# Depthwise convolution taps: five channel groups summed on VectorE in PSUM, two on TensorE, one shared by ScalarE and GpSimd

## The chip, the cores and the metric

The kernel runs on one core of a Trainium2 chip. The metric is the device time of one execution in microseconds (us). A core has five engines with queues of their own: TensorE (PE, matmuls into PSUM; its weight loads are shown as PEld), VectorE (DVE), ScalarE (ACT), GpSimd (POOL) and SyncE (SP, which issues most DMAs here). They meet through semaphores only.

## The reference, cut to what matters

Two layers; the first mixes tokens by a convolution module, the second by attention, and both end with an expert-retrieval mixer. The change lies in the convolution module alone, for 256 tokens and 1024 channels:

```python
h = x @ w_in + b_in
a, gate = jnp.split(h, 2, axis=-1)
h = a * jax.nn.sigmoid(gate)
h = lax.conv_general_dilated(h, w_dw[:, None, :], window_strides=(1,),
        padding=[(CONV_WIDTH - 1, 0)], feature_group_count=D_MODEL, ...) + b_dw   # 31 taps
h = jax.nn.silu(layer_norm(h, ln_g, ln_b))
return h @ w_out + b_out
```

The convolution is depthwise: each channel is the sum of 31 shifted copies of itself, each times one weight of that channel.

## The kernel before, in words

Channels lie on the 128 partitions, so the 1024 channels are eight groups (chunks 0 to 7) of 128 channels by 256 tokens, in fp32.

**The input projection.** TensorE makes 16 blocks (`project("conv_in")`, L379), value and gate of chunk 0, value and gate of chunk 1, and so on. Each weight block comes by DMA, ScalarE makes its rounded "high" part (L667), GpSimd its "low" rest (`make_low`, L321, a 128x1024 subtraction of two SBUF tiles), and three matmuls per 128 rows use the two. GpSimd makes 19 such lows, the 16 of this projection and the first three of the next weights. ScalarE empties each block from PSUM (L733) and raises `emptied`.

**The gated inputs.** `glu(k)` on VectorE waits until both blocks of chunk k are emptied and multiplies them into `padded[:, k]`, which has 30 zeros ahead of the 256 tokens (L1169). It raises `glu_ok`.

**The taps.** Chunks 0, 1 and then 5, 6, 7 are summed on VectorE (`DVE_CHUNKS`): one TENSOR_SCALAR for the first tap (L1184) and 30 SCALAR_TENSOR_TENSORs (L1188, sum = shifted input times tap + sum) per chunk. Inputs, taps and sums all lie in SBUF; in the trace all of them carry the name `big`. The instructions of the chunks of a group alternate. After each the engine waits until the one before it is done (`step_before`). Chunks 2, 3, 4 are summed on TensorE (`PE_CHUNKS`): for each tap ScalarE makes a diagonal matrix of the weights (`diagonal`, L718), and a matmul by it adds the shifted input into a PSUM bank of `y` (L466, two records of the trace each). ScalarE makes two diagonals after each projection block and the remaining 61 behind the last one, and copies the three finished sums out of PSUM (L742). The gated inputs of chunks 2, 3, 4 are made inside the first VectorE group, ahead of its tap 26.

**Behind the taps.** TensorE adds the eight chunks over all channels (`chunk_sum`, a matmul by ones into `work[:, 3]`, L460), in the order 0, 1, 2, 3, 4, 5, 6, 7, each waiting for its own chunk. VectorE takes the mean from it (L1198), subtracts it from all chunks (L1200), ScalarE squares (L747), TensorE adds again, and the normalised and activated result is the operand of the output projection (`combine_all("conv_out")`, L403). Nothing behind the mean can start before the last of the eight chunk sums. The order of each engine's work is the order in which its block of the program is written.

Of the kernel before, what the change touches and what calls it, by code (L numbers as in the profile page):

```python
# [10 lines left out]
ACT = mybir.ActivationFunctionType  # L11
ALU = mybir.AluOpType
# [4 lines left out]
T = 256  # L17
HALVES = T // P
KD = D // P
# [5 lines left out]
TAPS = 31  # L25
PAD = TAPS - 1
ROW = PAD + T + 2

PE_CHUNKS = (2, 3, 4)
DVE_CHUNKS = ((0, 1), (5, 6, 7))  # L30

HEADS = 8
NOPE, ROPE = 128, 64
# [25 lines left out]
DIAGONALS = 2  # L59
# [22 lines left out]
C_BIN, C_BDW, C_LNG, C_LNB, C_TAPS = 0, 2 * KD, 3 * KD, 4 * KD, 5 * KD  # L82
# [18 lines left out]
def program(nc, x_rows, x_cols, positions, conv_par, mla_par, ln_par, keys, w_uq, w_uk, w_uv,  # L101
            blocks, out):
    with ExitStack() as ctx:
# [3 lines left out]
        def sem(name):  # L107
            return ctx.enter_context(nc.semaphore(name))
# [20 lines left out]
        y = ctx.enter_context(nc.psum_tensor("y", [P, 4, 512], F32))  # L129

        def room(slot, width, dtype=None):

            flat = big[:].rearrange("p b t -> p (b t)")[:, slot * T:slot * T + width]
            return flat if dtype is None else flat.bitcast(dtype)
# [3 lines left out]
        conv_p = room(8, CONV_COLS)  # L138
        value = room(44, KD * T).rearrange("p (k t) -> p k t", k=KD)
        value_gate = room(52, KD * T).rearrange("p (k t) -> p k t", k=KD)  # L140
        padded = room(14, KD * ROW).rearrange("p (k t) -> p k t", k=KD)
        conv = room(24, KD * T).rearrange("p (k t) -> p k t", k=KD)
        squares = room(32, KD * T).rearrange("p (k t) -> p k t", k=KD)
        diagonals = room(60, len(PE_CHUNKS) * TAPS * P).rearrange("p (c w n) -> p c w n", w=TAPS, n=P)
        mean_c, var_c, std_c, rstd_c = (room(40 + n, T) for n in range(4))


# [80 lines left out]
        glu_ok = sem("glu_made")  # L228
        conv_done = sem("conv_done")
        diag_ok = sem("diagonals_made")  # L230
        pe_conv = sem("conv_on_tensor_engine")
        pe_conv_ok = sem("conv_on_tensor_engine_copied")
        stat_mm = sem("column_sums_made")
# [40 lines left out]

        def batches_before(layer):
            return layer * BATCHES

        def spread_gates(b):

# [44 lines left out]
        @block.gpsimd  # L324
        def _(pool):
            def low_stage(a, b):
                for c in range(a, b):
                    make_low(pool, nc.gpsimd, c)

            nc.gpsimd.iota(iota[:], [[1, P]], base=0, channel_multiplier=0,  # L330
                           allow_small_or_imprecise_dtypes=True).then_inc(consts, 1)
            nc.gpsimd.memset(ident[:], 0.0).then_inc(pool_fill, 1)
            nc.gpsimd.memset(ones[:], 1.0).then_inc(consts, 1)
            nc.gpsimd.memset(padded[:, :, 0:PAD], 0.0).then_inc(consts, 1)
            pool.wait_ge(pool_fill, 1)
            nc.gpsimd.affine_select(out=ident[:], in_=ident[:], compare_op=ALU.not_equal, fill=1.0,
                                    base=0, pattern=[[-1, P]], channel_multiplier=1).then_inc(consts, 1)
            low_stage(0, FIRST["conv_out"] + RING)

            for layer in range(DEPTH):  # L340
                low_stage(FIRST[f"wq{layer}"], FIRST[f"wq{layer}"] + RING)

                u0 = FIRST[f"u{layer}"]
                low_stage(u0 + RING, u0 + PICK_LOWS[0])
                low_stage(u0 + PICK_LOWS[1], u0 + EARLY + 4)
                if layer == 0:
                    low_stage(FIRST["mla_in"], end_of["mla_in"])
                    nc.gpsimd.memset(mask, 0.0).then_inc(pool_fill, 1)
                    nc.gpsimd.memset(room(108, 4 * 2 * T), 0.0).then_inc(consts, 1)
                    pool.wait_ge(pool_fill, 2)  # L350

                    nc.gpsimd.memset(mask[0:CHUNK, CHUNK:P], MASKED).then_inc(consts, 1)
                    nc.gpsimd.memset(mask[0:CHUNK, 3 * P - CHUNK:3 * P], MASKED).then_inc(consts, 1)
                    low_stage(FIRST["mla_out"], end_of["mla_out"])
# [3 lines left out]
        def _(pe):  # L358
# [108 lines left out]
                                          start=(w == 0), stop=(w == TAPS - 1))  # L467
                mm.then_inc(pe_conv, 1)
            by_vector = [k for chunks in DVE_CHUNKS for k in chunks]
            order = by_vector[:2] + list(PE_CHUNKS) + by_vector[2:]  # L470
            for n, k in enumerate(order):
                if k in PE_CHUNKS:
                    pe.wait_ge(pe_conv_ok, PE_CHUNKS.index(k) + 1)
                else:
                    pe.wait_ge(conv_done, by_vector.index(k) + 1)
                mm = chunk_sum(0, conv, k, n)
# [177 lines left out]
        def _(act):  # L654
# [59 lines left out]
            def diagonal(n):  # L714

                c, w = n // TAPS, n % TAPS
                at = C_TAPS + PE_CHUNKS[c] * TAPS + w
                A(diagonals[:, c, w, :], ident[:], ACT.Identity,  # L718
                  scale=conv_p[:, at:at + 1]).then_inc(diag_ok, 1)


            for t in range(2 * KD):
# [12 lines left out]
                make_high(t + RING)  # L735
                for n in range(DIAGONALS * t, DIAGONALS * (t + 1)):
                    diagonal(n)
            for n in range(DIAGONALS * 2 * KD, len(PE_CHUNKS) * TAPS):
                diagonal(n)
            for c, k in enumerate(PE_CHUNKS):  # L740
                act.wait_ge(pe_conv, c + 1)
                A(conv[:, k, :], y[:, c, 0:T], ACT.Identity,  # L742
# [165 lines left out]
        def _(dve):  # L908
# [254 lines left out]
            dve.wait_ge(consts, 4)  # L1163
            V.tensor_copy(iota16[:], iota[:])
            dve.wait_ge(conv_par_in, 16)
            tap = lambda k, w: conv_p[:, C_TAPS + k * TAPS + w:C_TAPS + k * TAPS + w + 1]
            def glu(k):
                dve.wait_ge(emptied, 2 * k + 2)
                V.tensor_tensor(padded[:, k, PAD:PAD + T], value[:, k, :], value_gate[:, k, :],  # L1169
                                ALU.mult).then_inc(glu_ok, 1)  # L1170
            for chunks in DVE_CHUNKS:
                for k in chunks:
                    glu(k)

                for w in range(TAPS):
                    if chunks == DVE_CHUNKS[0] and w == TAPS - 5:
                        for k in PE_CHUNKS:
                            glu(k)
                    for k in chunks:
                        if w == TAPS - 1:  # L1180
                            dve.wait_ge(v_step, count[0])
                        if w == 0:
                            dve.wait_ge(glu_ok, k + 1)
                            ins = V.tensor_scalar(conv[:, k, :], padded[:, k, 0:T], tap(k, 0),  # L1184
                                                  conv_p[:, C_BDW + k:C_BDW + k + 1],
                                                  ALU.mult, ALU.add)
                        else:
                            ins = V.scalar_tensor_tensor(conv[:, k, :], padded[:, k, w:w + T],  # L1188
                                                         tap(k, w), conv[:, k, :],
                                                         ALU.mult, ALU.add)  # L1190
                        if w < TAPS - 1:
                            step_before(ins)
                        else:
                            ins.then_inc(conv_done, 1)

            dve.wait_ge(pe_conv_ok, len(PE_CHUNKS))
            dve.wait_ge(stat_mm, 1)
            step(V.tensor_scalar(mean_c, work[:, 3, 0:T], 1.0 / D, None, ALU.mult))  # L1198
            for k in range(KD):
# [240 lines left out]
```

## Time and profile before

| what | value |
|---|---|
| time, median of 3 runs | 1947.51 us (1946.43 to 1947.70) |
| the profiled execution's own time | 1947.65 us |
| its span | 1945.5 us |
| busy over the span: PE, DVE, ACT, POOL | 95%, 68%, 47%, 14% |
| first column sum of the convolution (L460) ends | 121.2 us after the span's start |

The busy shares are means over stages with different limits. The change lies in the first 122 us; what stands behind starts from the mean of the convolution and takes its own time. In rows of the trace, times are us from the span's start.

### The profile page before, as it was taken

The numbers are of one execution on the slowest core, as the hardware profiler recorded it, in microseconds if no ns is written. First come the engines' busy times: TensorE is split into PE (matmuls) and PEld (weight loads), VectorE is DVE, ScalarE is ACT, GpSimd is POOL, SyncE is SP. The second block draws the span as 40 slices with busy tenths as digits, with TensorE's granted clock in tenths as the row PEclk, the third lists the DMA queues.
The fourth block names the chain that finished last, engine by engine and source line by source line (L and its number), as shares of the span: only waits on it lengthen the run. The fifth ranks groups of instructions, "written<-read, shape, count | busy, mean of one in ns | idle before, by whom it ended". The sixth has DMA issues, their size and how long they took to land.

```text
span 1945.5 us, 31829 instructions
## 1 busy us (share of the span) xinstructions
PE 1851.2 (95%) x12456; PEld 1694.5 (87%) x12456; DVE 1332.4 (68%) x2392; ACT 923.6 (47%) x1588; POOL 278.6 (14%) x123
## 2 busy tenths in 40 slices
PE   7688999999999999999979899999999999999997
PEld 7677999999999888888867699999999998888886
DVE  5975595888975566666684547948889556666666
ACT  6533544454444555555542345444544445555553
POOL 7201285100000000000050305560000000000000
PEclk9898999999999999999989899999999999999999
DMA  7204565555555666666660245565555566666664
GB/s 251 66 27 130 153 184 171 155 163 152 159 167 179 212 194 194 194 193 192 195 218 27 67 151 152 164 178 158 161 156 162 172 203 191 194 194 194 195 194 131
DMA packets 87844, 320.60 MB, mean 165 GB/s; under 512 B 9872, under 2 KB 10384, under 8 KB 87568
## 3 DMA queue, kind: packets, MB, share of 16 engines
q1 hardware_dynamic: 84672, 307.94, 52.0%
q10 hardware_dynamic: 3024, 10.62, 1.6%
q8 instruction: 100, 1.64, 0.3%
q14 instruction: 48, 0.39, 0.1%
HBM read 317.48 MB, written 1.05 MB: 164 GB/s over the span
## 4 chain that ended last, share of the span: by engine, by line
PE 90%; DVE 7%; issue 1%; ACT 1%; DMA 0%; POOL 0%; DVEq 0%; SPq 0%; ACTq 0%
PE work L379 43%; PE y L403 37%; PE y L620 3%; PE y L466 2%; PE work L507 1%; PE y L593 1%; DVE x L949 1%; DVE x L956 1%; DVE low L321 1%; PE work L521 1%; DVE big L1240 1%; DVE big L1036 0%; PE work L460 0%; DVE x L942 0%; PE y L557 0%
## 5 line engine op out<-in xcount | busy, mean ns | idle before, releaser
L667 ACT ACTIVATE high<-raw 128x1024 fp32r<-128x1024 f32 x583 | 613.8, 1054 | 487.0 <-PE work L379 441.5
L321 DVE TENSOR_TENSOR low<-raw,high 128x1024 fp32r<-128x1024 f32 x473 | 579.7, 1226 | 308.6 <-ACT high L667 307.6
L379 PE MATMUL work<-xT_high,high 128*128 128x256 f32 x2488 | 714.9, 287 | 16.6 <-POOL low L321 9.9
L379 PE MATMUL work<-xT_low,high 128*128 128x256 f32 x2488 | 706.9, 284 | 0.0
L379 PE MATMUL work<-xT_high,low 128*128 128x256 f32 x2488 | 706.5, 284 | 0.0
L379 PEld LDWEIGHTS work<-xT_high,high 128*128 128x128 f32 x2488 | 480.5, 193 | 20.1 <-POOL low L321 10.1
L379 PEld LDWEIGHTS work<-xT_low,high 128*128 128x128 f32 x2488 | 480.8, 193 | 0.0
L379 PEld LDWEIGHTS work<-xT_high,low 128*128 128x128 f32 x2488 | 480.3, 193 | 0.0
L321 POOL TENSOR_TENSOR low<-raw,high 128x1024 fp32r<-128x1024 f32 x110 | 275.2, 2508 | 1027.1 <-ACT high L667 1026.9
L403 PE MATMUL y<-high,xT_high 128*128 128x512 f32 x1088 | 338.1, 392 | 6.5 <-DVE xT_low L1211 5.2
L403 PE MATMUL y<-low,xT_high 128*128 128x512 f32 x1088 | 336.0, 390 | 0.0
L403 PE MATMUL y<-high,xT_low 128*128 128x512 f32 x1088 | 335.8, 390 | 0.0
L888 ACT ACTIVATE xT_high<-big 128x256 fp32r<-128x256 f32 x256 | 107.2, 420 | 338.8 <-PE y L403 338.8
L403 PEld LDWEIGHTS y<-high,xT_high 128*128 128x128 f32 x1088 | 204.7, 189 | 50.2 <-issue 7.2
L403 PEld LDWEIGHTS y<-low,xT_high 128*128 128x128 f32 x1088 | 205.0, 188 | 42.9
L403 PEld LDWEIGHTS y<-high,xT_low 128*128 128x128 f32 x1088 | 204.8, 188 | 42.8
L1146 DVE TENSOR_TENSOR xT_low<-big,xT_high 128x256 fp32r<-128x256 f32 x256 | 108.6, 425 | 137.2 <-ACT xT_high L888 137.2
L1080 DVE TENSOR_TENSOR aux<-aux,gate 128x1024 f16<-128x1024 f16 x128 | 86.5, 717 | 0.1
L1188 DVE SCALAR_TENSOR_TENSOR big<-big 128x256 f32<-128x256 f32 x150 | 85.6, 653 | 0.2
L1070 DVE TENSOR_TENSOR aux<-iota,index 128x2048 f16<-128x2048 f16 x64 | 77.9, 1217 | 0.1
L620 PE MATMUL y<-aux 128*128 128x128 f16 x1024 | 68.3, 220 | 5.4 <-DVE aux L1080 5.4
L620 PEld LDWEIGHTS y<-aux 128*128 128x128 f16 x1024 | 57.4, 98 | 8.4 <-DVE aux L1080 5.8
(158 smaller groups left out, 1039.7 us busy)
## 6 DMA issues: line engine op xcount, KB each, us to landing
raw<-u SPq DMA_DIRECT2D x256, 512.0 KB, 3.6
raw<-v SPq DMA_DIRECT2D x256, 512.0 KB, 4.2
raw<-wq SPq DMA_DIRECT2D x32, 512.0 KB, 3.7
raw<-conv_in SPq DMA_DIRECT2D x16, 512.0 KB, 4.5
aux<-ln_par ACTq DMA_DIRECT2D x9, 512.0 KB, 5.6
raw<-conv_out SPq DMA_DIRECT2D x8, 512.0 KB, 3.6
raw<-mla_out SPq DMA_DIRECT2D x8, 512.0 KB, 5.3
raw<-mla_in SPq DMA_DIRECT2D x7, 512.0 KB, 4.3
```

Of the source, the lines that this page charges most:

```text
L321: ops.tensor_tensor(low[:, slot, :], raw[:, slot, :], high[:, slot, :].bitcast(F32), ALU.subtract).then_inc(low_made[slot], 1)
L379: mm = nc.tensor.matmul(work[:, bank, 0:T], w[:, s, cols], m[:, k, :], start=(k == 0 and n == 0), stop=(k == KD - 1 and n == 2))
L403: mm = nc.tensor.matmul(y[:, 2 * h + m, :], a[:, a_slot, rows], v[:, s, m * 512:(m + 1) * 512], start=(start and n == 0), stop=(stop and n ...
L466: mm = nc.tensor.matmul(y[:, c, 0:T], diagonals[:, c, w, :], padded[:, k, w:w + T], start=(w == 0), stop=(w == TAPS - 1))
L507: mm = nc.tensor.matmul(work[:, j % 4, 0:T], w[:, k, :], latent_n[:, k0 + k, :], start=(k == 0), stop=(k == chunks - 1))
L620: mm = nc.tensor.matmul(y[:, 2 * q + t // 4, cols], onehots[:, q, 2, token], onehots[:, q, part, token], start=(part == 0), stop=(part == 1))
L667: A(high[:, slot, :], raw[:, slot, :], ACT.Copy).then_inc(high_made, 1)
L888: A(xT_high[:, c % RING, :], big[:, c - v0, :], ACT.Copy).then_inc(a_high, 1)
L1070: step(V.tensor_tensor(in_pairs(onehots[:, q, 1:3].rearrange("p q n -> p (q n)")), each.rearrange("p t (n d) -> p t n d", d=2), index2[:, ...
L1080: ins = V.tensor_tensor(in_pairs(onehots[:, q, part]), in_pairs(onehots[:, q, 1]), gate2[:, b, part].unsqueeze(2).to_broadcast([P, BATCH, ...
L1146: V.tensor_tensor(xT_low[:, c % RING, :], big[:, c - v0, :], xT_high[:, c % RING, :].bitcast(F32), ALU.subtract).then_inc(a_low, 1)
L1188: ins = V.scalar_tensor_tensor(conv[:, k, :], padded[:, k, w:w + T], tap(k, w), conv[:, k, :], ALU.mult, ALU.add)
```

## The change

Chunks 0, 1 and then 2, 3, 4 are now VectorE's, and their running sums lie in PSUM (banks 2 and 3 of `y`) until the last tap, which writes to SBUF. Chunks 5 and 6 are TensorE's. Chunk 7 is made by two engines: ScalarE multiplies the shifted input by each tap into one of six SBUF buffers (31 products), and GpSimd adds the products into two running sums, by even and odd taps, and these into one another (30 additions of 128x256). The gated inputs of chunks 5, 6, 7 are made inside the second VectorE group, ahead of its taps 3, 6 and 11. ScalarE's 30 remaining diagonals alternate with the products, and both stand behind a wait for the gated input of chunk 7. TensorE's column sums are taken in the order 0, 1, 5, 6, 2, 3, 4, 7.

```diff
-PE_CHUNKS = (2, 3, 4)
-DVE_CHUNKS = ((0, 1), (5, 6, 7))
+PE_CHUNKS = (5, 6)
+DVE_CHUNKS = ((0, 1), (2, 3, 4))
+POOL_CHUNK = 7
+PRODUCTS = 6
+GLU_AT = {3: 5, 6: 6, 11: 7}
...
+        products = room(0, PRODUCTS * T).rearrange("p (s t) -> p s t", t=T)
+        pool_sums = room(40, 2 * T).rearrange("p (s t) -> p s t", s=2)
...
             low_stage(0, FIRST["conv_out"] + RING)
+
+            for w in range(2, TAPS):
+                pool.wait_ge(product_ok, w + 1)
+                total, product = pool_sums[:, w % 2, :], products[:, w % PRODUCTS, :]
+                if w >= 4:
+                    pool.wait_ge(pool_step, w - 3)
+                nc.gpsimd.tensor_tensor(total, products[:, w - 2, :] if w < 4 else total, product,
+                                        ALU.add).then_inc(pool_step, 1)
+            pool.wait_ge(pool_step, TAPS - 2)
+            nc.gpsimd.tensor_tensor(conv[:, POOL_CHUNK, :], pool_sums[:, 0, :], pool_sums[:, 1, :],
+                                    ALU.add).then_inc(pool_conv, 1)
...
-            order = by_vector[:2] + list(PE_CHUNKS) + by_vector[2:]
+            order = by_vector[:2] + list(PE_CHUNKS) + by_vector[2:] + [POOL_CHUNK]
             for n, k in enumerate(order):
-                if k in PE_CHUNKS:
+                if k == POOL_CHUNK:
+                    pe.wait_ge(pool_conv, 1)
+                elif k in PE_CHUNKS:
...
-            for n in range(DIAGONALS * 2 * KD, len(PE_CHUNKS) * TAPS):
-                diagonal(n)
+            act.wait_ge(glu_ok, POOL_CHUNK + 1)
+            for w in range(TAPS):
+                if w >= PRODUCTS:
+                    act.wait_ge(pool_step, 1 if w == PRODUCTS else max(2, w - PRODUCTS - 1))
+                bias = conv_p[:, C_BDW + POOL_CHUNK:C_BDW + POOL_CHUNK + 1] if w == 0 else 0.0
+                A(products[:, w % PRODUCTS, :], padded[:, POOL_CHUNK, w:w + T], ACT.Identity,
+                  bias=bias, scale=tap(POOL_CHUNK, w)).then_inc(product_ok, 1)
+                n = DIAGONALS * 2 * KD + w
+                if n < len(PE_CHUNKS) * TAPS:
+                    diagonal(n)
...
-            for chunks in DVE_CHUNKS:
+            for g, chunks in enumerate(DVE_CHUNKS):
                 for k in chunks:
                     glu(k)
 
+                sums = [y[:, 2 + (n // 2 + g) % 2, n % 2 * T:(n % 2 + 1) * T] for n in range(len(chunks))]
                 for w in range(TAPS):
-                    if chunks == DVE_CHUNKS[0] and w == TAPS - 5:
-                        for k in PE_CHUNKS:
-                            glu(k)
-                    for k in chunks:
-                        if w == TAPS - 1:
-                            dve.wait_ge(v_step, count[0])
+                    if g == 1 and w in GLU_AT:
+                        glu(GLU_AT[w])
+                    for k, total in zip(chunks, sums):
...
-                            ins = V.tensor_scalar(conv[:, k, :], padded[:, k, 0:T], tap(k, 0),
+                            ins = V.tensor_scalar(total, padded[:, k, 0:T], tap(k, 0),
...
-                            ins = V.scalar_tensor_tensor(conv[:, k, :], padded[:, k, w:w + T],
-                                                         tap(k, w), conv[:, k, :],
+                            ins = V.scalar_tensor_tensor(conv[:, k, :] if w == TAPS - 1 else total,
+                                                         padded[:, k, w:w + T], tap(k, w), total,
                                                          ALU.mult, ALU.add)
...
+            dve.wait_ge(pool_conv, 1)
```

VectorE's order of the taps before, from the gated inputs of chunks 0 and 1 to the last tap (L1169 is `glu`, L1184 the first tap of a chunk, L1188 the others; `big` is SBUF):

```order
L1169 TENSOR_TENSOR big<-big 128x256 x2
L1184 TENSOR_SCALAR big<-big 128x256 x2
L1188 SCALAR_TENSOR_TENSOR big<-big 128x256 x50
L1169 TENSOR_TENSOR big<-big 128x256 x3
L1188 SCALAR_TENSOR_TENSOR big<-big 128x256 x10
L1169 TENSOR_TENSOR big<-big 128x256 x3
L1184 TENSOR_SCALAR big<-big 128x256 x3
L1188 SCALAR_TENSOR_TENSOR big<-big 128x256 x90
```

The same engine and place in the changed kernel, from the end of the first group (L1201 is now `glu`, L1214 and L1218 the taps, `y` is PSUM):

```order
L1218 SCALAR_TENSOR_TENSOR y<-big,y 128x256 x58
L1218 SCALAR_TENSOR_TENSOR big<-big,y 128x256 x2
L1201 TENSOR_TENSOR big<-big 128x256 x3
L1214 TENSOR_SCALAR y<-big 128x256 x3
L1218 SCALAR_TENSOR_TENSOR y<-big,y 128x256 x6
L1201 TENSOR_TENSOR big<-big 128x256
L1218 SCALAR_TENSOR_TENSOR y<-big,y 128x256 x9
L1201 TENSOR_TENSOR big<-big 128x256
L1218 SCALAR_TENSOR_TENSOR y<-big,y 128x256 x15
L1201 TENSOR_TENSOR big<-big 128x256
L1218 SCALAR_TENSOR_TENSOR y<-big,y 128x256 x57
L1218 SCALAR_TENSOR_TENSOR big<-big,y 128x256 x3
```

VectorE still has 150 such taps and 8 gated inputs. The second operand and the result of the taps are now in PSUM, and the gated inputs that TensorE, ScalarE and GpSimd wait for (the single L1201 rows) stand 6, 15 and 30 taps into the second group; the first of TensorE's stood 50 taps into the first.

ScalarE before, from the last projection block (L733 empties it, L667 makes a high, L718 are diagonals) to the copies of TensorE's sums (L742) and the squares (L747):

```order
L733 ACTIVATE big<-work,big 128x256
L667 ACTIVATE high<-raw 128x1024
L718 ACTIVATE big<-ident,big 128x128 x63
L742 ACTIVATE big<-y,big 128x256 x3
L744 DMA big<-keys 128x256
L747 ACTIVATE big<-big 128x256 x8
```

ScalarE now, the last of the 31 products (L768) and 30 diagonals (L743) that stand there, and what follows (L775 copies TensorE's sums, L780 squares):

```order
L768 ACTIVATE big<-big 128x256
L743 ACTIVATE big<-ident,big 128x128
L768 ACTIVATE big<-big 128x256
L743 ACTIVATE big<-ident,big 128x128
L768 ACTIVATE big<-big 128x256
L775 ACTIVATE big<-y,big 128x256 x2
L777 DMA big<-keys 128x256
L780 ACTIVATE big<-big 128x256 x8
```

The run of diagonals that followed the last projection block at once is replaced by an alternation of products and diagonals, the first of which waits for the gated input of chunk 7.

## Rows read from the trace of the kernel before

**Rows 1.** The chain of waits, 0 to 135 us: start, length, what.

```profile
9.90 48.80 PE work L379 x384
58.70 15.58 issue
74.28 43.43 PE y L466 x186
117.71 3.47 PE work L460 x16
```

**Rows 2.** VectorE in order of time: start, length, engine, line, operation, tiles, count.

```profile
24.69 0.81 DVE L1169 TENSOR_TENSOR big<-big 128x256 f32<-128x256 f32 x1 [4.85 <-ACT big L733]
25.42 2.82 DVE L1184 TENSOR_SCALAR big<-big 128x256 f32<-128x256 f32 x2
...
73.77 1.08 DVE L1169 TENSOR_TENSOR big<-big 128x256 f32<-128x256 f32 x3
...
80.89 35.91 DVE L1188 SCALAR_TENSOR_TENSOR big<-big 128x256 f32<-128x256 f32 x90
121.28 0.42 DVE L1198 TENSOR_SCALAR big<-work 128x256 f32<-128x256 f32 x1 [4.47 <-PE work L460]
```

**Rows 3.** L1188 from 29 to 62 and 81 to 116.5 us: ns min/median/max.

```profile
L1188 DVE SCALAR_TENSOR_TENSOR big<-big x22: 472/2575/2685, 28.6 to 60.6; 128x256 f32<-128x256 f32 x22
...
L1188 DVE SCALAR_TENSOR_TENSOR big<-big x90: 477/489/491, 80.9 to 116.3; 128x256 f32<-128x256 f32 x90
```

**Rows 4.** GpSimd in order of time, at the projection's end and at 155 us.

```profile
51.60 2.54 POOL L321 TENSOR_TENSOR low<-raw,high 128x1024 fp32r<-128x1024 f32 x1 [0.41 <-ACT high L667]
...
57.37 2.64 POOL L321 TENSOR_TENSOR low<-raw,high 128x1024 fp32r<-128x1024 f32 x1 [0.27 <-ACT high L667]
...
155.53 7.95 POOL L321 TENSOR_TENSOR low<-raw,high 128x1024 fp32r<-128x1024 f32 x3 [92.65 <-ACT high L667]
```

**Rows 5.** VectorE in order of time, 155 to 165 us (y is PSUM).

```profile
155.69 3.27 DVE L956 SCALAR_TENSOR_TENSOR x<-x,stats,aux 128x1024 f32<-128x1024 f32 x1
158.88 1.21 DVE L940 TENSOR_TENSOR x<-x,y 128x1024 f32<-128x1024 f32 x1
...
161.76 2.80 DVE L949 SCALAR_TENSOR_TENSOR x<-x,stats,aux 128x1024 f32<-128x1024 f32 x1
```

**Rows 6.** Groups of instructions by form, whole span: busy us, mean ns of one.

```profile
L848 ACT ACTIVATE big<-work 128x256 f32<-128x256 f32 x80 | 29.4, 367 | 0.0
L1101 DVE TENSOR_TENSOR big<-work,big 128x256 f32<-128x256 f32 x52 | 21.4, 418 | 5.2 <-ACT work L854 5.2
L854 ACT ACTIVATE work<-work 128x256 f32<-128x256 f32 x52 | 19.1, 367 | 0.0
```

**Rows 7.** ScalarE in order of time, behind the last projection block.

```profile
60.06 18.54 ACT L718 ACTIVATE big<-ident,big 128x128 f32<-128x128 f32 x63
```

**Rows 8.** Groups by form, ScalarE, 256 and 512 columns.

```profile
L842 ACT ACTIVATE big<-y 128x512 f32<-128x512 f32 x16 | 9.5, 595 | 3.9 <-PE y L593 3.9
L756 ACT ACTIVATE big<-big 128x256 f32<-128x256 f32 x8 | 4.7, 596 | 0.8 <-DVE big L1208 0.8
L747 ACT ACTIVATE big<-big 128x256 f32<-128x256 f32 x8 | 2.8, 418 | 4.0 <-DVE big L1200 4.0
L780 ACT ACTIVATE big<-work 128x256 f32<-128x256 f32 x7 | 2.7, 379 | 10.4 <-PE work L379 10.4
```

**Rows 9.** Groups by form, GpSimd, 0 to 140 us.

```profile
L321 POOL TENSOR_TENSOR low<-raw,high 128x1024 fp32r<-128x1024 f32 x19 | 47.0, 2478 | 14.0 <-ACT high L667 13.8
L334 POOL MEMSET big<- 128x240 f32 x1 | 0.3, 299 | 0.0
L332 POOL MEMSET ident<- 128x128 f32 x1 | 0.2, 205 | 0.0
```

**Rows 10.** TensorE by stretches: length, busy us (records), granted clock, DMA share, GB/s.

```profile
74.00:80.00 6.00, 5.71 (x14) 0.50 0.00 1
82.00:117.00 35.00, 35.00 (x164) 1.00 0.00 0
```

More of the change, by code:

```diff
@@ L230, in program @@
         diag_ok = sem("diagonals_made")
+        product_ok = sem("tap_products_made")
+        pool_step = sem("pool_step")
+        pool_conv = sem("conv_on_pool")
         pe_conv = sem("conv_on_tensor_engine")
@@ L276, in batches_before, with tap @@
             return layer * BATCHES
+        def tap(k, w):
+            at = C_TAPS + k * TAPS + w
+            return conv_p[:, at:at + 1]
         def spread_gates(b):
@@ L1165, in _ @@
             dve.wait_ge(conv_par_in, 16)
-            tap = lambda k, w: conv_p[:, C_TAPS + k * TAPS + w:C_TAPS + k * TAPS + w + 1]
             def glu(k):
@@ L1194, in _ @@
                             ins.then_inc(conv_done, 1)
+                    if w == TAPS - 2:
+                        dve.wait_ge(v_step, count[0])
             dve.wait_ge(pe_conv_ok, len(PE_CHUNKS))
+            dve.wait_ge(pool_conv, 1)
             dve.wait_ge(stat_mm, 1)
```

## The prediction, written before the changed kernel was run

> **What bounds the kernel now.** I read the chain of waits first. TensorE projects from 9.90 to 58.70 us, then the chain holds 15.58 us of nothing, then 43.43 us of tap matmuls, then all eight column sums in 3.47 us, ending at 121.2 [rows 1]. The matmuls begin late because the gated input of their first chunk (the three GLUs at 73.77) stands behind 50 taps in VectorE's queue [rows 2]. VectorE's own taps end at 80.89 + 35.91 = 116.8, and it then idles 4.47 us for TensorE's sum [rows 2]. So the stage has two nearly equal ends, and both follow from how slowly VectorE's first group goes.
>
> Why it is slow stands in the durations of one tap. From 81 us on one takes 489 ns, and 90 of them take 35.91 us, a pitch of (35.91 - 0.49)/89 = 0.398 us. Between 29 and 62 us the median is 2575 ns [rows 2, 3]. That is the time of one GpSimd low, 2.5 to 2.6 us [rows 4]: VectorE waits each time until a GpSimd instruction has ended.
>
> Which operands make it wait is shown behind the convolution, while GpSimd makes three lows from 155.53 to 163.48 [rows 4]. The two instructions with two SBUF tensors of 1024 columns took 3.27 and 2.80 us. Between them a third of the same size, which takes one operand from PSUM (x and y), took 1.21 us [rows 5]. On this reading an operand in PSUM frees VectorE of GpSimd.
>
> **The change part by part.**
>
> *The taps in PSUM.* VectorE keeps 150 taps and 10 other instructions here; what changes is their pace in the first group. The unknown is the price of a sum that is read from and written to PSUM. Reading: an addition of 256 columns with one PSUM operand takes 418 ns, and the three GLUs, all SBUF, take 1.08 us together, about 0.33 apart and 0.42 for the last [rows 2, 6]; no difference. Writing: VectorE does not write PSUM in this trace. ScalarE's does, in place in one bank, and costs 367 ns, as into SBUF [rows 6]. So one end of the price is 0.398 us, the other a bank that reads and writes in turns. For that I double the part of an instruction that goes with its columns: (1.21 - 0.42)/768 is 1.03 ns a column, 0.26 us for 256 [rows 5, 6], giving 0.66 us. I take 0.398, by ScalarE's row.
>
> First group: its two first taps were held to 28.2 us (25.42 + 2.82) [rows 2]. 60 taps x 0.398 = 23.9, so it ends at 52.1.
>
> Then three GLUs and three first taps, all reading SBUF, meet the lows that begin at 51.60 and about 54.5 and 57.37 [rows 4]. The lower end is no meeting, 6 x 0.33 = 2.0, to 54.1. The upper is that each low lets two through, as it did the taps (22 in 32 us, with lows 2.9 us apart [rows 3, 4]): the last pair waits for 57.37 + 2.64 = 60.0, and the second group's other taps begin at 60.4. The first taps read one SBUF tensor and now write PSUM, which no row shows; the row next to them, the two at 25.42, was held. I take 60.4.
>
> The Trainium skill, "VectorE: DVE Perf Modes", section "Mode 2×_2P", has the holding form of such an instruction need SBUF at both of its ports. By that rule the three first taps would not be held, and the forecast would be some 2 us lower; rows 2 hold only the SBUF form.
>
> Second group: 30 taps and three single GLUs, 11.9 + 1.0 = 12.9, put the gated input of chunk 7 at 73.3; the other 60 taps take 23.9, so VectorE ends at 97.2. One more low follows that of 57.37 at the same distance and is over by 63, so these GLUs meet at most its end.
>
> *TensorE.* It has 62 tap records for 186. The first chunk's GLU is done at 60.4 + 6 x 0.398 + 0.33 = 63.1. At full clock a record takes 35.00/164 = 0.213 us, at half clock 5.71/14 = 0.41 [rows 10]. Chunk 5 is through by 76.3, or by about 79.5 if TensorE has to run its first 6 us at half clock as it did from 74.28. Chunk 6 is then paced by ScalarE's diagonals.
>
> *ScalarE* now waits from 60 to 73.3, where it had made 63 diagonals in 18.54 us, 0.293 each [rows 7]. Then 31 products and 30 diagonals alternate. A product has 128 columns more than a diagonal: (595 - 379)/256 = 0.84 ns a column [rows 8], so 0.293 + 0.11 = 0.40. Bounds from forms of 256 columns are 0.34 (eight squares in 2.8 us) and 0.60 (the scaled Silu, alone) [rows 8], 10.5 to 18.6 us for all 31. I take 31 x 0.40 + 30 x 0.293 = 21.2, to 94.5. Behind it wait the copies of TensorE's two sums, done at about 95.5 (0.38 to 0.6 us a copy by [rows 8]). It adds no length to the path as long as VectorE ends at 97.
>
> *GpSimd* adds 30 times. No row shows 256 columns. Nearest: 1024 in 2478 ns. Two memsets give a fixed part of 0.1 us (299 and 205 ns at 240 and 128 columns) [rows 9], so (2.48 - 0.1)/4 + 0.1 = 0.70 us; bounds are 0.62 (a fourth) and 2.48 (no shrinking). It gets a product every 0.40 + 0.293 = 0.69 us, starts at about 75.2 with the third, and is done near 75.2 + 30 x 0.70 = 96.2. Beside the others, hence nothing, up to a length of about 0.75.
>
> *The column sums.* One record takes 3.47/16 = 0.217 us, a chunk 0.43 [rows 1]. Those of 0, 1, 5, 6 run from 95.5 to 97.2; those of 2, 3, 4 can follow at 97.2 and end at 98.5; chunk 7's ends at 99.0. Before, all eight ended at 121.2. What stands behind them is unchanged and starts earlier by **22.2 us**. The chain through VectorE decides it; TensorE, ScalarE and GpSimd end within 2 us ahead of it.
>
> The sum is made in the profiled execution: 1947.65 us, of which 1945.5 are span; it lies 0.14 above the median of the runs. 1947.65 - 22.2 = 1925.4.
>
> **The rivals.**
>
> *A sum in PSUM costs more.* For: no VectorE row writes PSUM. Against: rows 6 on both sides of the operation. Each extra 10 ns is 1.5 us over 150 taps. From 0.147 us more a tap (22.2/150) it is slower than before; at the upper end of 0.66 it is 150 x 0.26 = 39 - 22 = 17 slower, 1965.
>
> The Trainium skill, "VectorE: DVE Perf Modes", section on the TRN2 errata, gives 120 cycles of fixed cost for a PSUM source against 58 for SBUF. As a mechanism of this kernel that is about 0.065 us on each of 150 taps, 9.7 us, and 1935. Rows 6 (418 ns with a PSUM operand) speak against it.
>
> *VectorE is still held* (the side on which it is slower). If the SBUF operand alone suffices to be held by GpSimd, the first group goes as before. By 63.2 us VectorE has done 23 taps of it (22 from 28.6 on [rows 3] and one before); the other 37 take it to 77.9, and with 2.0 and 12.9 us as above chunk 7's input comes at 92.8. From 94.7 GpSimd adds without pause, and each addition lets one tap through: 30 times 0.70 and about 0.2 of the tap (bounds 0 and 0.4), to 122; the 25 taps then left go to 132, the sums to 134: 13 us later than 121.2, 1960.5. It decides as soon as a tap lasts as long as the GpSimd instruction beside it. Against it: 1.21 us between 3.27 and 2.80 [rows 5].
>
> *GpSimd becomes the end.* At 1.0 us an addition it ends at 105.3, the sums at 105.9: 15 us gained, 1932. From (120.7 - 75.2)/30 = 1.5 us it is slower than before.
>
> *TensorE falls to its lower clock* in chunk 6, where it works some two thirds of the time (0.43 of 0.69 us). In the trace it stood at half clock after the pause of 15.58 us [rows 1, 10]. Then 31 taps x 0.82 from about 79.5 end at 105, and 16 sum records of 0.41 at about 112: 9 us gained, 1938.
>
> **How the numbers follow.** The forecast, 1925.4, has a chance of 0.74; its own range is 1921 to 1929 (first taps not held, -2; products or waits dearer by 10%, +2; a pause of TensorE that costs clock behind the sums, +-2). Dearer PSUM has 0.10, 0.07 for its small form (1935) and 0.03 for the one that is slower. Still held, 0.05. GpSimd the end, 0.05, of which 0.01 slower. Lower clock, 0.04. No effect that can be told, 0.02. Faster by over 0.2% (3.9 us, about what a measurement can tell from no change): 0.74 + 0.07 + 0.04 + 0.04 = 0.89; slower 0.03 + 0.05 + 0.01 = 0.09; within, 0.02. For 8 in 10 the range runs from 1920 to 1937.
>
> **What would show it.** Right: the first group's 60 taps at about 0.4 us apart while GpSimd makes lows, ending near 52; chunk 7's GLU near 73; products and diagonals about 0.69 a pair; GpSimd additions of 0.7; the last column sum near 99, after which the rows repeat before, 22 us earlier. Wrong: taps of 2.5 us before 60, a tap pitch over 0.45 from 64 on, or a wait of the last column sum for GpSimd or for the copy of chunk 6.

## The result and the profile after

The changed kernel takes 1919.47 us (median of 4 runs, 1918.9 to 1920.47), the kernel before 1946.97 beside it (4 runs, 1945.38 to 1947.7). The ratio is 0.986, 95% interval 0.9843 to 0.9878: 27.5 us faster where 22.2 were forecast. The profiled execution took 1918.9 us, its span 1917.0, 28.5 less than before. Of these, 25.2 are won by the end of the first column sums, at 96.0 instead of 121.2, and 3.3 in the second layer, in code that the change does not touch.

The chain of waits after, 0 to 98 us (start, length, what), answers to [rows 1]:

```profile
38.50 20.43 PE work L402 x168
58.94 1.86 issue
60.80 31.70 PE y L489 x124
92.49 3.47 PE work L483 x16
```

The empty stretch between the projection and the taps shrank from 15.58 to 1.86 us, and the 124 tap matmuls that are left take 31.70 us instead of 43.43.

VectorE in order of time after, to be held against [rows 2]:

```profile
24.92 0.98 DVE L1214 TENSOR_SCALAR y<-big 128x256 f32<-128x256 f32 x2
25.82 22.80 DVE L1218 SCALAR_TENSOR_TENSOR y<-big,y 128x256 f32<-128x256 f32 x58
...
49.51 5.14 DVE L1201 TENSOR_TENSOR big<-big 128x256 f32<-128x256 f32 x3
54.58 1.43 DVE L1214 TENSOR_SCALAR y<-big 128x256 f32<-128x256 f32 x3
55.92 2.43 DVE L1218 SCALAR_TENSOR_TENSOR y<-big,y 128x256 f32<-128x256 f32 x6
58.27 2.42 DVE L1201 TENSOR_TENSOR big<-big 128x256 f32<-128x256 f32 x1
...
70.35 0.41 DVE L1201 TENSOR_TENSOR big<-big 128x256 f32<-128x256 f32 x1
70.69 22.41 DVE L1218 SCALAR_TENSOR_TENSOR y<-big,y 128x256 f32<-128x256 f32 x57
93.20 1.26 DVE L1218 SCALAR_TENSOR_TENSOR big<-big,y 128x256 f32<-128x256 f32 x3
96.08 0.42 DVE L1231 TENSOR_SCALAR big<-work 128x256 f32<-128x256 f32 x1 [1.61 <-PE work L483]
```

All 60 taps of the first group run at one pace while GpSimd makes lows beside them: 58 in 22.80 us, a pitch of (22.80 - 0.48)/57 = 0.392. The GLUs, which have SBUF operands only, are still held: the three at 49.51 take 5.14 us, the one at 58.27 takes 2.42, and both times a low runs beside them. GpSimd after, answering to [rows 4], and its additions:

```profile
51.84 2.53 POOL L333 TENSOR_TENSOR low<-raw,high 128x1024 fp32r<-128x1024 f32 x1 [0.36 <-ACT high L692]
54.72 2.40 POOL L333 TENSOR_TENSOR low<-raw,high 128x1024 fp32r<-128x1024 f32 x1 [0.35 <-ACT high L692]
58.05 4.86 POOL L333 TENSOR_TENSOR low<-raw,high 128x1024 fp32r<-128x1024 f32 x2 [0.93 <-ACT high L692]
72.86 20.08 POOL L357 TENSOR_TENSOR big<-big 128x256 f32<-128x256 f32 x29 [9.95 <-ACT big L768]
93.02 0.73 POOL L360 TENSOR_TENSOR big<-big 128x256 f32<-128x256 f32 x1
```

Two of the 31 products on ScalarE, a diagonal left out between them; they begin 0.69 us apart:

```profile
71.60 0.49 ACT L768 ACTIVATE big<-big 128x256 f32<-128x256 f32 x1
...
72.29 0.49 ACT L768 ACTIVATE big<-big 128x256 f32<-128x256 f32 x1
```

TensorE by stretches (length, busy and records, granted clock, DMA share, GB/s), answering to [rows 10]:

```profile
62.00:68.00 6.00, 6.00 (x30) 1.00 0.50 162
...
84.00:92.00 8.00, 8.00 (x24) 1.00 0.00 1
```

In chunk 6 it got a tap only every 0.69 us, and the clock stayed at 1.00, its 2.4 GHz.

The other 3.3 us lie at about 1000 us, where VectorE works out the angles of the second layer: eight steps that reduce them (L1240 before, L1273 after), a clamp to their range (L1241, L1274) and three instructions behind it. First before (VectorE, then GpSimd in the same stretch), then after (the same):

```profile
997.12 9.95 DVE L1240 SCALAR_TENSOR_TENSOR big<-big 128x256 f32<-128x256 f32 x8
1007.11 4.73 DVE L1241 TENSOR_SCALAR big<-big 128x256 f32<-128x256 f32 x1
1011.87 2.35 DVE L1243 TENSOR_SCALAR big<-big 128x256 f32<-128x256 f32 x1
1014.26 2.50 DVE L1244 TENSOR_TENSOR big<-big 128x256 f32<-128x256 f32 x1
1016.79 0.29 DVE L1245 TENSOR_SCALAR big<-big 128x256 f32<-128x256 f32 x1
1017.00 0.42 DVE L1249 TENSOR_SCALAR big<-work 128x256 f32<-128x256 f32 x1
```

```profile
1007.00 2.41 POOL L321 TENSOR_TENSOR low<-raw,high 128x1024 fp32r<-128x1024 f32 x1 [0.67 <-ACT high L667]
...
1009.71 1.81 POOL L349 MEMSET big<- 128x2048 f32 x1
```

```profile
971.91 10.00 DVE L1273 SCALAR_TENSOR_TENSOR big<-big 128x256 f32<-128x256 f32 x8
981.94 0.29 DVE L1274 TENSOR_SCALAR big<-big 128x256 f32<-128x256 f32 x1
982.27 2.47 DVE L1276 TENSOR_SCALAR big<-big 128x256 f32<-128x256 f32 x1
984.78 0.43 DVE L1277 TENSOR_TENSOR big<-big 128x256 f32<-128x256 f32 x1
985.24 1.76 DVE L1278 TENSOR_SCALAR big<-big 128x256 f32<-128x256 f32 x1
988.03 0.42 DVE L1282 TENSOR_SCALAR big<-work 128x256 f32<-128x256 f32 x1 [1.04 <-PE work L457]
```

```profile
985.04 1.80 POOL L372 MEMSET big<- 128x2048 f32 x1
```

The same four instructions on SBUF operands, the clamp and the three behind it, take 0.29 and 0.43 us when they slip between two of GpSimd's, and 1.76 to 4.73 when they do not. Before, three of the four were caught, 9.87 us for all; after, two, 4.95 us. The work that follows had come to wait for them before, and after it waits for TensorE.

### The profile page after: what moved, and what is told of

Its sections match the earlier page's. It is cut to its first block, busy times and chain, and to the rows that moved or that the text cites. A ratio compares the mean times of both kernels' runs of the same rounds, so it can differ in the third digit from the quotient of the medians.

```text
span 1917.0 us, 31762 instructions
## 1 busy us (share of the span) xinstructions
PE 1838.8 (96%) x12394; PEld 1678.4 (88%) x12394; DVE 1308.9 (68%) x2392; ACT 925.4 (48%) x1587; POOL 298.5 (16%) x153
## 4 chain that ended last, share of the span: by engine, by line
PE 91%; DVE 6%; issue 1%; ACT 1%; DMA 1%; POOL 0%; DVEq 0%; ACTq 0%; SPq 0%
PE work L402 44%; PE y L426 38%; PE y L645 3%; PE y L489 2%; PE work L532 1%; PE y L618 1%; DVE x L982 1%; DVE x L989 1%; DMA raw<-conv_in 1%; DVE low L333 1%; PE work L546 1%; ACT high L692 0%; PE work L483 0%; POOL low L333 0%; DVE big L1069 0%
## 5 line engine op out<-in xcount | busy, mean ns | idle before, releaser
L1179 DVE TENSOR_TENSOR xT_low<-big,xT_high 128x256 fp32r<-128x256 f32 x256 | 108.6, 425 | 137.4 <-ACT xT_high L921 137.4
L1218 DVE SCALAR_TENSOR_TENSOR y<-big,y 128x256 f32<-128x256 f32 x145 | 57.2, 476 | 0.0
```

What stands on the lines that cost most here:

```text
L1179: V.tensor_tensor(xT_low[:, c % RING, :], big[:, c - v0, :], xT_high[:, c % RING, :].bitcast(F32), ALU.subtract).then_inc(a_low, 1)
L1218: ins = V.scalar_tensor_tensor(conv[:, k, :] if w == TAPS - 1 else total, padded[:, k, w:w + T], tap(k, w), total, ALU.mult, ALU.add)
```

## Experiments

The theory: a PSUM operand lets VectorE go on while GpSimd works; that is most of the gain; the rest comes from chunk 7, which two idle engines take. The rival: the gain comes from the new shares and order of the work, and where the sums lie matters little.

**e1_psum_only**: the kernel before, with the sums of its first VectorE group in PSUM and nothing else.

```diff
+                        total = y[:, 3, k * T:(k + 1) * T] if first_group else conv[:, k, :]
...
-                            ins = V.scalar_tensor_tensor(conv[:, k, :], padded[:, k, w:w + T],
-                                                         tap(k, w), conv[:, k, :],
+                            ins = V.scalar_tensor_tensor(conv[:, k, :] if w == TAPS - 1 else total,
+                                                         padded[:, k, w:w + T], tap(k, w), total,
```

> The kernel before, with one thing of the change: the running sums of VectorE's first group (chunks 0 and 1) lie in PSUM. Which engine sums which chunk, and the order of the gated inputs, stay as before. Theory (an operand in PSUM frees VectorE of GpSimd): the 60 taps of the first group go at 0.395 us from about 25.8 and end near 53 with the three gated inputs in between held for some 5 us; TensorE starts its tap matmuls behind the projection at about 59, 93 taps x 0.434 = 40.4 to 99.3, column sums to 102.8 instead of 121.2. 18.4 us gained, about 1929. Rival (the gain is the new split of the chunks, PSUM gives nothing by itself): taps of 2.5 us as before, column sums at 121, 1947.

Measured: 1928.06 us against 1945.67, ratio 0.9911 (0.9894 to 0.9927). VectorE, and the tap matmuls in the chain:

```profile
25.86 19.67 DVE L1190 SCALAR_TENSOR_TENSOR y<-big,y 128x256 f32<-128x256 f32 x50
45.45 6.12 DVE L1169 TENSOR_TENSOR big<-big 128x256 f32<-128x256 f32 x3
```

```profile
58.53 40.16 PE y L466 x186
```

The 50 taps that had kept the GLUs back until 73.77 [rows 2] are over at 45.5, and TensorE starts without a pause. Where two sums lie is alone worth 17.6 us, close to the 18.4 expected; the theory's first half stands.

**e2_sbuf_sums**: the changed kernel with its sums back in SBUF, all else as changed.

```diff
-                sums = [y[:, 2 + (n // 2 + g) % 2, n % 2 * T:(n % 2 + 1) * T] for n in range(len(chunks))]
+                sums = [conv[:, k, :] for k in chunks]
```

> The changed kernel with the running sums back in SBUF; all else as changed. Theory: the first group is held by the lows as before (22 taps in 32 us), and GpSimd's 30 additions hold the second group again, one tap for each; column sums end at about 134, as worked out for the rival that VectorE is still held, 38 us later than the 96.0 of the changed kernel: about 1957, slower than before. Rival (the split is the gain): column sums near 96 to 100, 1919 to 1923.

Measured: 1962.43 us, ratio 1.0083 (1.0066 to 1.01): slower than the kernel before. VectorE, then GpSimd's 29 additions into the running sums (ns min/median/max) and the first of them in the chain of waits:

```profile
92.90 25.24 DVE L1218 SCALAR_TENSOR_TENSOR big<-big 128x256 f32<-128x256 f32 x60
137.51 0.42 DVE L1231 TENSOR_SCALAR big<-work 128x256 f32<-128x256 f32 x1 [19.37 <-PE work L483]
```

```profile
L357 POOL TENSOR_TENSOR big<-big x29: 721/726/21052, 95.1 to 135.1; 128x256 f32<-128x256 f32 x29
```

```profile
95.08 21.06 POOL big L357
```

The new shares without PSUM lose time, so the rival falls. The two parts do not add up: with the old shares PSUM is worth 17.6 us (e1), with the new ones over 40 (e2 against the changed kernel), and the new shares win only where the sums lie in PSUM. The end of the sums came near what was expected (137.4 for 134), and the first group was held as expected, but the second group went the other way. The additions did not hold a tap each: the first of them was itself held for 21 us, until VectorE's stream of taps broke. VectorE made 57 taps there, 0.47 us each, up to 115.5; then it waits for its last sums (`dve.wait_ge(v_step, ...)` ahead of the last tap), GpSimd's addition ends at 116.1, and the last three taps take 0.76 to 0.94 us. The median addition took 0.73 us, as in the changed kernel. ScalarE, with six product buffers, stood still for 18.8 us over it, and TensorE's chunk 6 with it.

**e3_no_pool**: the changed kernel without the shared chunk; VectorE sums six chunks, TensorE takes 6 and 7.

```diff
-PE_CHUNKS = (5, 6)
-DVE_CHUNKS = ((0, 1), (2, 3, 4))
+PE_CHUNKS = (6, 7)
+DVE_CHUNKS = ((0, 1), (2, 3, 4, 5))
-GLU_AT = {3: 5, 6: 6, 11: 7}
+GLU_AT = {3: 6, 6: 7}
```

> The changed kernel without the chunk that ScalarE and GpSimd share: VectorE sums chunks 0, 1 and then 2, 3, 4, 5 in PSUM, TensorE 6 and 7, the gated inputs of 6 and 7 ahead of taps 3 and 6 of the second group. VectorE then has 30 taps and a first tap more, 31 x 0.395 = 12.2 us, and ends at 94.5 + 12.2 = 106.7, the last column sum at about 107.6 instead of 96.0: 1931, and 13.6 us better than before. If GpSimd's additions had been in VectorE's way (a tap pitch over 0.395 in the changed kernel's second group), less than 12 us would be lost by taking them away.

Measured: 1932.46 us, ratio 0.993 (0.9914 to 0.9947). VectorE's last taps:

```profile
103.60 1.65 DVE L1196 SCALAR_TENSOR_TENSOR big<-big,y 128x256 f32<-128x256 f32 x4
107.78 0.42 DVE L1208 TENSOR_SCALAR big<-work 128x256 f32<-128x256 f32 x1 [2.53 <-PE work L471]
```

VectorE ends at 105.25 instead of 94.46, and the sums at 107.8 instead of 96.1. Handing chunk 7 to ScalarE and GpSimd is worth 11.7 us of the stage, near the 30 taps more at 0.392 that VectorE would have (11.8). Without the shared chunk the new shares win nothing over the old ones: e1, with sums in PSUM and the old shares, took 1928.06.

**e4_diag_first**: ScalarE's 30 diagonals ahead of its wait, so that TensorE is not paced by them. A single run.

```diff
+            for n in range(DIAGONALS * 2 * KD, len(PE_CHUNKS) * TAPS):
+                diagonal(n)
             act.wait_ge(glu_ok, POOL_CHUNK + 1)
...
-                n = DIAGONALS * 2 * KD + w
-                if n < len(PE_CHUNKS) * TAPS:
-                    diagonal(n)
```

> The changed kernel with ScalarE's last 30 diagonals made ahead of its wait for the gated input of chunk 7 instead of between the products. ScalarE idles there from 61 to 70.8. Theory (in the changed kernel TensorE, paced by ScalarE's pairs of 0.69 us, starts the column sums last, at 92.5, and VectorE is only about half a us ahead of being last): TensorE's taps go at 0.434 and end near 88, the products at 0.40, but the column sums end only at about 95.3, with VectorE's last tap at 94.5 and two chunk sums; 0.6 us gained. Rival (ScalarE alone is the bound): column sums at about 91.5, 4.5 us gained. GpSimd shows its own pace here, since products come faster than 0.69: 0.62 to 0.70 us an addition.

Measured: 1923.69 us. TensorE in order of time, and by stretches:

```profile
93.14 2.84 PE L483 MATMUL work<-big,ones 128*128 128x256 f32 x8 [3.56 <-DVE big L1217]
97.51 5.41 PE L483 MATMUL work<-big,ones 128*128 128x256 f32 x16 [1.53 <-ACT big L779]
```

```profile
94.00:96.00 2.00, 1.98 (x6) 0.53 0.00 0
...
98.00:100.00 2.00, 2.00 (x6) 0.50 0.00 0
```

TensorE is done with the taps 5.3 us sooner and gains nothing, where 0.6 us were expected: it pauses 3.56 us for VectorE, its clock falls to half (1.2 GHz) soon after its return, and the second column sums take 5.41 us instead of 3.72. In this run, at least, a faster pace of the diagonals does not help.

**after_again**: the changed kernel once more, to see what repeats.

> The changed kernel once more, unaltered, with a new trace. The first trace gained 25.0 us up to the projection behind the convolution and 3.3 us more in the second layer, in code that the change does not touch: VectorE's chain of angles there (tensor_scalar and tensor_tensor forms with all operands in SBUF) ran between GpSimd's lows, where in the trace of before three of its instructions were held for 4.7, 2.4 and 2.5 us. Theory (that part is chance, decided by when a low starts): the convolution part again ends its column sums at 96.0 +- 0.5; the holds in the second layer may come back, and then the time lies near 1922, else near 1919. Rival (the 3.3 us belong to the change): both traces alike, 1919.

Measured: 1920.34 us (1916.52 to 1921.8), ratio 0.9873 (0.9853 to 0.9893). In its trace the column sums end at 94.1, 1.9 us sooner than in the first trace of the same kernel; 26.8 us are won by the start of the second layer's angles and 1.4 behind it. The angles themselves win nothing here: the clamp that took 0.29 us above takes 0.29 again, but the three after it 4.67, 2.48 and 2.35. The stage's gain repeats to within 2 us; the second layer's is drawn anew.

**e5_glu_late**: the gated inputs of chunks 5, 6, 7 closer together and past the last lows. **e7_both** adds the edit of e6 below.

```diff
-GLU_AT = {3: 5, 6: 6, 11: 7}
+GLU_AT = {6: 5, 7: 6, 8: 7}
```

> The changed kernel with the gated inputs of chunks 5, 6, 7 ahead of taps 6, 7, 8 of the second group instead of 3, 6, 11. Theory: the one of chunk 5 was held for 2 us by a low (2.42 us at 58.27); behind 62.9 none is, so VectorE ends at 92.4 instead of 94.5, and the input of chunk 7 is made at about 66 instead of 70.8. ScalarE's pairs of 0.69 us then end at 87.7, GpSimd at 89, TensorE (from 63.3 on) at 88.5; VectorE is the last, column sums at 92.4 + 0.87 = 93.3 instead of 96.0: 2.7 us gained in the stage, about 1917 where the second layer runs as in the first trace of the changed kernel. Rival (TensorE's start decides): it starts 2.5 us later, at 63.3, so its taps and the column sums end later, at 98.

> The changed kernel with both edits, the gated inputs of chunks 5, 6, 7 ahead of taps 6, 7, 8 and the second layer's angles in PSUM. If the two act apart, it is the changed kernel's best second layer and 2.7 us less in the convolution: 1916 to 1917, with less spread from run to run than the changed kernel.

Measured: e5 1920.79 us (ratio 0.9874, 0.9854 to 0.9895), no gain over the changed kernel; e7 1914.68 (0.9853, 0.9831 to 0.9875), near the 1916 to 1917 expected, but its five runs spread over 8.3 us (1912.37 to 1920.65), where less spread than the changed kernel's was expected. The chain in e5:

```profile
58.07 4.26 issue
```

Chunk 5's later GLU costs TensorE a pause of 4.26 us, after which its clock stood at 0.82 from 58 to 64 us and 0.96 to 80. Chunk 7's input came 5.5 us earlier, and VectorE ended at 92.5, but the taps of TensorE set the end.

**e6_angle_psum**: the kernel before, with the second layer's angles in PSUM.

```diff
-        angle, turns, turns_hi, turns_lo = (room(13 + n, T) for n in range(4))
+        _, turns, turns_hi, turns_lo = (room(13 + n, T) for n in range(4))
+        angle = y[:, 0, 0:T]
```

> The kernel before, with nothing of the change but one tile of the second layer, VectorE's angles, in PSUM instead of SBUF, so that the eight scalar_tensor_tensor steps and the clamp behind them have at most one SBUF tensor. Theory (holding by GpSimd, where all tensors are in SBUF, is what costs the second layer some 3 us in some executions): the eight steps take 0.45 us each instead of up to 2.6, the clamp 0.3 to 0.45 instead of 4.7, VectorE waits for TensorE's sums of squares before the root, and the time is 2.5 to 3.3 us less than that of the kernel before with the holds, in every run: 1942 to 1944. Rival (VectorE's chain is not on the path there): no difference, 1946.

Measured: 1938.97 us (12 runs, 1937.36 to 1940.27) against 1946.07 (17 runs, 1939.63 to 1947.77), ratio 0.997 (0.9959 to 0.9981). VectorE:

```profile
997.37 3.67 DVE L1241 SCALAR_TENSOR_TENSOR y<-big,y 128x256 f32<-128x256 f32 x8
1001.07 0.43 DVE L1242 TENSOR_SCALAR y<-y 128x256 f32<-128x256 f32 x1
...
1013.08 0.42 DVE L1250 TENSOR_SCALAR big<-work 128x256 f32<-128x256 f32 x1 [9.72 <-PE work L435]
```

The same chain is done 9.72 us before it is wanted. The mechanism was as expected, the size about twice the 2.5 to 3.3 us expected: 7.1 us between the medians, 5.9 between the means, by which the ratio goes. The two traces differ by 8.4 us: 3.9 at the end of this chain (1013.08 instead of 1017.00) and 1.6 in the scaling of the vectors that follows, whose first three products took 1.28 us where before they took 2.88. The rest lies behind and was not followed to a cause. Four of the 17 runs of before were at 1939.6 to 1940.0, near this kernel's median. That fits runs in which few holds were drawn; no trace was taken of them.

**e9_after_angle**: the changed kernel with the edit of e6.

> The changed kernel with the second layer's angles in PSUM alone. Theory (the spread of the changed kernel from run to run, and 5 to 6 us of its time, are holds of VectorE in the second layer; the later gated inputs gave nothing, since TensorE lost to its clock what VectorE gained): 1914.5, as with both edits. Rival (the two edits are worth something only together): 1917.

Measured: **1913.01 us** (1912.53 to 1914.87) against 1945.89, ratio 0.983 (0.9817 to 0.9844). It has the lowest median of all kernels here, 7.3 us under after_again's. Its runs spread over 2.3 us, those of after_again over 5.3; but e7 and e8, which have the same edit, spread over 8.3 and 5.0, so that angles in PSUM make the time steadier is not shown.

**e8_lows_late**: e9, with the last three lows of the projection behind GpSimd's additions and the three GLUs earlier.

```diff
-GLU_AT = {3: 5, 6: 6, 11: 7}
+GLU_AT = {3: 5, 5: 6, 9: 7}
...
-            low_stage(0, FIRST["conv_out"] + RING)
+            low_stage(0, FIRST["conv_out"])
...
+            low_stage(FIRST["conv_out"], FIRST["conv_out"] + RING)
```

> The changed kernel with three edits: the second layer's angles in PSUM; GpSimd's last three lows of this stage (for the output projection) behind its 30 additions instead of ahead of them; the gated inputs of chunks 5, 6, 7 ahead of taps 3, 5, 9 of the second group. Theory (VectorE and the start of TensorE are both late for GpSimd's lows): the input of chunk 5 is made near 57 without being held, so TensorE starts its taps behind the projection at once and keeps its clock; VectorE ends near 92.2; TensorE, paced by ScalarE's pairs from about 65 on, near 88; GpSimd's additions near 88 and its lows near 95; last column sum near 93. That is 3 us less than the changed kernel in this stage, with the second layer's holds gone 1911 to 1912. Rival (TensorE runs dry between its taps and VectorE's last chunks, and its clock falls as when the diagonals were made first): the second set of column sums takes 5.4 instead of 3.7 us, and half of the gain is gone: 1913 to 1914.

Measured: 1914.59 us, ratio 0.9839 (0.9826 to 0.9853), no better than e9, where 1911 to 1912 were expected. VectorE, then GpSimd:

```profile
94.36 4.60 DVE L1235 TENSOR_TENSOR big<-big 128x256 f32<-128x256 f32 x8
```

```profile
89.39 6.95 POOL L334 TENSOR_TENSOR low<-raw,high 128x1024 fp32r<-128x1024 f32 x3
```

The sums end at 93.8, as meant, but the lows now meet the eight subtractions of the mean (4.60 us instead of 2.77). TensorE pauses 3.36 us over that, its clock is 0.60 between 96 and 100 us, and its second sums take 5.22 us instead of 3.72. Here the collision that was moved came back elsewhere.

**e10_first_tap_sbuf**: the first taps of group 0 written to SBUF, as before the change. A single run.

```diff
-                            ins = V.tensor_scalar(total, padded[:, k, 0:T], tap(k, 0),
+                            ins = V.tensor_scalar(conv[:, k, :] if g == 0 else total, padded[:, k, 0:T], tap(k, 0),
```

> The changed kernel, in which only the first tap of chunks 0 and 1 writes its sum to SBUF, and the second tap reads it there. Theory (a first tap that writes SBUF is held by a low, one that writes PSUM is not, and this was the first error of the forecast): the pair of first taps takes 2.8 us instead of 0.98, and the second taps, with two SBUF tensors, are held for one low more: the 60th tap of the group ends 4 to 5 us later than 49.6. Rival (the short pair was chance): at most the second taps are held, and the pair stays at 0.98.

Measured: 1921.27 us. VectorE:

```profile
24.48 2.81 DVE L1214 TENSOR_SCALAR big<-big 128x256 f32<-128x256 f32 x2
27.21 0.88 DVE L1218 SCALAR_TENSOR_TENSOR y<-big 128x256 f32<-128x256 f32 x2
...
50.92 3.30 DVE L1201 TENSOR_TENSOR big<-big 128x256 f32<-128x256 f32 x3
```

Written to SBUF the two take 2.81 us, to PSUM 0.98, from the same source. The second taps, expected to be held for a low more, took 0.88 us: no low ran beside them (one ended at 27.1, the next began at 28.5), so the run says nothing of them. The group comes to its GLUs 1.4 us later and not 4 to 5, and these then take 3.30 us instead of 5.14, since they wait for a low that ends at about 54 in either case. VectorE's last tap ends at 93.35, between 94.46 and 92.58 in the two traces of the changed kernel, so no later end is shown.

## Why the prediction was off, and what of it held

The mechanism held, and each rival fell. *Sums in PSUM dearer*: the pitch is 0.392 against 0.398 us. An estimate from the figures of the Trainium skill, "VectorE: DVE Perf Modes", section on the TRN2 errata, had put it some 0.065 us higher; the trace does not show it. *VectorE still held*: e1 against it. The price of this rival, worked out with one tap let through for each addition, came near that of e2, but by luck: there an addition waited for the taps. *GpSimd the end*: 30 additions took 20.9 us, 21.0 in the forecast. *Lower clock*: 1.00 through chunk 6. ScalarE's 61 instructions took 21.25 us, 21.2 in the forecast.

Two steps of the sum failed. The first taps were taken as held by the lows ("the row next to them, the two at 25.42, was held. I take 60.4"); they were not, and the second group's other taps began at 55.92. And with "What stands behind them is unchanged" the second layer was put at nothing; it gave 3.3 us in the profiled execution.

The end of the sums was forecast at 99.0 and came at 96.0, in the second trace at 94.1. By steps of the first trace:

- *The first taps of chunks 0 and 1.* They were put at "held to 28.2", carried over from the SBUF form; the next tap began at 25.82, 2.4 us earlier. The rule of the Trainium skill that the prediction set beside its sum ("VectorE: DVE Perf Modes", section "Mode 2×_2P") was right: such an instruction, from SBUF to PSUM, was not held (0.98 us, against 2.81 in e10, which writes SBUF). By e10 this pair alone is not shown to move the end.
- *The meeting of three GLUs and three first taps.* 8.3 us were forecast, 49.51 to 55.92 is 6.4. The same error: the first taps took 1.43 us for three with a low beside them, where in e1, which writes these three to SBUF, they took 3.10. With the step above it is 4.5 us.
- *The GLU of chunk 5.* Forecast 0.33 us; it met a low and took 2.42. The prediction said that these would "meet at most its end", from the lows' times before; VectorE came 4.5 us sooner than that, and so into the low. It gave back some 2 us, and VectorE's end was off by 2.7 us instead of 4.5. That one miss took back nearly half of the other was luck: in e9's trace the same GLU, at 57.88, slipped in ahead of a low and took 0.41.
- *The chunk sums.* The prediction put the sums of 2, 3 and 4 behind VectorE's last tap and had VectorE's chain decide. Those of 2 and 3 can go ahead of it, so VectorE alone would have ended them at 94.46 + 2 x 0.43 = 95.3. What decided was TensorE, which left chunk 6 at 92.49, paced by ScalarE, and then made eight sums in 3.47 us: 95.96.
- *What stands behind is unchanged.* The instructions were; their collisions with GpSimd were not. The second layer gave 3.3 us in one trace and 1.4 in another, and e6 shows that 5.9 to 7.1 lie there. The term was missing, though [rows 3] already held the mechanism. With 25.2 and 26.8 us of stage in the two traces, the 27.5 between the medians leaves 0.7 to 2.3 for it. Whether the changed kernel draws fewer holds there on average, or did so in these runs, stays open.

One slip has no part in the sum: TensorE has 124 tap records for 186, 62 for each of its two chunks.

So the profiled execution came out 6.5 us below the forecast: 3.0 in the stage, 3.3 in the second layer, 0.2 outside the span. The median is 5.9 below it, and 0.5 below the lower end (1920) of the prediction's wider range.

## What to carry to other kernels

Where GpSimd works beside VectorE, look at the operands: a running sum in PSUM costs VectorE's taps nothing here (0.392 against 0.398 us) and takes them out of GpSimd's way, which a far larger redistribution of the work did not (e1 and e2). Before moving such collisions in time, take away their cause; e6 and e9 did that with two lines, while e5 and e8 moved them and gained nothing. An engine that is paced just below full use can be as well placed as one that finishes early and pauses: TensorE's early finish in e4, a single run, came back as half clock. And look at the spread of a group before its mean: e2's 29 additions took 1.40 us on average, but not one of them did.

## What the runs showed of the hardware

- In the collision of VectorE and GpSimd either can be the one that waits: VectorE beside lows of 2.5 us (taps of 2575 ns, [rows 3]), GpSimd beside VectorE's unbroken taps: one addition of 256 columns stood for 21.05 us beside them, while the 57 taps took 473 to 478 ns each; once the stream had broken, the last three took 760 to 942 ns (e2).
- A GpSimd memset can hold VectorE too. In the changed kernel the last of the four instructions at the angles took 1.76 us instead of 0.29; it began at 985.24, inside a memset of 128x2048 that ended at 986.84, and ended at 987.00. Before, the clamp of 4.73 us began in a low and ended at 1011.84, behind the same memset (1011.52).
- The clamp with source and result in PSUM takes 0.43 us (e6), in SBUF and not held 0.29 (after): for this instruction PSUM is the dearer place where nothing collides, for the taps it is not.
- After a pause of 3.56 us TensorE's clock was 1.00 up to 94 us, 0.53 from 94 to 96 and 0.50 from 98 to 100 (e4); after one of 4.26 us it was 0.82 on average from 58 to 64 (e5). It stayed at 1.00 after one of 1.86 us and through the paced chunk 6 (after).
